# Folding a 512-point Fourier sum onto 257 and 255 frequencies in a transformer kernel

## The diff under test

The cosine is even and the sine odd about token 256, so tokens t and 512-t are added or subtracted before the transform. The evacuation of `if` now makes `fT` hold the 257 sums (tokens 0 and 256 alone) and the 255 differences: ScalarE copies the two end columns and the upper half, and VectorE adds and subtracts. `-fa` multiplies the sums by the cosines alone and the differences by the sines alone, in four groups of four 128-column matmuls, and a fifth group for token 256 (one output partition, `f_mid`). `dft` computes, for each of 4 groups, 257 even frequencies (two matmuls of 257 columns and one with a single row) and 255 odd ones (two matmuls of 255 columns), and its evacuation adds and subtracts them to give all 512. `if` and `dft` are now evacuated by ScalarE and VectorE together; the table read from memory is 640 x 512 instead of 512 x 1024, of which 384 rows are loaded.

```diff
@@ -77,10 +77,11 @@
         "eidx": full(np.arange(NE)), "gidx": full(np.arange(4)), "blk": full(np.arange(NOV)),
         "erow": full(EROWS * np.arange(NE)), "late": full(NE - LATE + np.arange(LATE)),
     }
-    t = np.arange(T)
-    angt = 2 * np.pi * (t[:, None] * t[None, :] % T) / T
-    return (np.concatenate([np.asarray(parts[n], np.float32) for n in CO], 1),
-            np.concatenate([np.cos(angt), np.sin(angt)], 1).astype(np.float32))
+    half = T // 2
+    angt = 2 * np.pi * (np.arange(half + P)[:, None] * np.arange(half + 1)[None, :] % T) / T
+    fold = np.concatenate([np.cos(angt), np.sin(angt)[:, 1:half]], 1)
+    fold[half + 1:] = 0
+    return np.concatenate([np.asarray(parts[n], np.float32) for n in CO], 1), fold.astype(np.float32)
 
 
 
@@ -127,9 +128,9 @@
     unit("iv", "A" * 8)
     unit("iq", "AAAA")
     unit("iz", "DDDD")
-    unit("if", "AAAA")
-    unit("-fa", "A" * 8)
-    unit("dft", "AAAA")
+    unit("if", "DDDD")
+    unit("-fa", "A" * 5)
+    unit("dft", "DDDD")
     unit("-gs", "DD")
     unit("-ot", "DDDD")
     unit("wp0", "")
@@ -358,7 +359,10 @@
         tbuf = at(116, 4).rearrange("p (b t) -> p b t", b=2)
         raw = at(184, 6)[:, 0:1320].rearrange("p (b y x) -> p b y x", b=2, y=10)
         rawc = at(190, 3)[:, 0:516].rearrange("p (b x) -> p b x", b=2)
-        fy = at(80, 16).rearrange("p (k q n) -> p k q n", k=KT, q=4)
+        fy = at(80, 8).rearrange("p (k r n) -> p k r n", k=2, r=2)
+        f_mid = at(88, 2)
+        HALF = T // 2
+        fold = at(120, 4).rearrange("p (c t) -> p c t", c=4)
         ktok = at(80, 12).rearrange("p (c h d) -> p c h d", c=6, h=H)
         vtok = at(92, 12).rearrange("p (c h d) -> p c h d", c=6, h=H)
         N_PE, N_ACT, N_DVE, N_POOL = delta_counts()
@@ -459,7 +463,7 @@
             if name in ("ik", "iv", "iq", "iz", "if"):
                 return k8, cols(a["w_in_2"][0], {"f": 0, "q": 512, "k": 1024, "v": 1536, "z": 2048}[name[1]])
             if name == "dft":
-                return k4, a["dft_t"].rearrange("(k p) n -> p k n", p=P)
+                return slot[:, 0:3 * T].rearrange("p (k n) -> p k n", k=3), a["dft_t"].rearrange("(k p) n -> p k n", p=P)
             if name[:2] == "wp":
                 return k8, cols(a["w_out_2"][0], 512 * h)
             if name[:3] == "mod":
@@ -658,22 +662,30 @@
 
             unit_evacuated(pe, "if")
             g0 = first_group["-fa"]
-            for k in range(KT):
-                for q in range(2):
-                    g = g0 + 2 * k + q
-                    evacuated(pe, g - 4)
-                    for i in range(2):
-                        l = nc.tensor.matmul(PB[g % 4][:, 256 * i:256 * i + 256], fT[:, 2 * q + i, k * P:(k + 1) * P],
-                                             C["dft"], start=True, stop=True)
-                    l.then_inc(sem("group_done"), 1)
+            for n, (k, r) in enumerate(((0, 0), (0, 1), (1, 0), (1, 1))):
+                evacuated(pe, g0 + n - 4)
+                for c in range(4):
+                    l = nc.tensor.matmul(PB[(g0 + n) % 4][:, P * c:P * c + P], fT[:, c, HALF * r + P * k:HALF * r + P * k + P],
+                                         C["dft"][:, P * r:P * r + P], start=True, stop=True)
+                l.then_inc(sem("group_done"), 1)
+            evacuated(pe, g0)
+            for c in range(4):
+                l = nc.tensor.matmul(PB[(g0 + 4) % 4][0:1, P * c:P * c + P], fT[:, c, HALF:HALF + 1], C["dft"][:, 0:P], start=True,
+                                     stop=True)
+            l.then_inc(sem("group_done"), 1)
             unit_evacuated(pe, "-fa")
             loaded(pe, "dft")
             g0 = first_group["dft"]
             for q in range(4):
-                pe_group(pe, g0 + q, PB[(g0 + q) % 4][:],
-                         [fy[:, k, q, P * r:P * r + P] for k in range(KT) for r in range(2)],
-                         [W["dft"][:, k, T * r:T * r + T] for k in range(KT) for r in range(2)])
-
+                b = PB[(g0 + q) % 4]
+                evacuated(pe, g0 + q - 4)
+                f = slice(P * q, P * q + P)
+                for k in range(2):
+                    nc.tensor.matmul(b[:, 0:HALF + 1], fy[:, k, 0, f], W["dft"][:, k, 0:HALF + 1], start=(k == 0), stop=False)
+                nc.tensor.matmul(b[:, 0:HALF + 1], f_mid[0:1, f], W["dft"][0:1, 2, 0:HALF + 1], start=False, stop=True)
+                for k in range(2):
+                    l = nc.tensor.matmul(b[:, HALF + 1:T], fy[:, k, 1, f], W["dft"][:, k, HALF + 1:T], start=(k == 0), stop=(k == 1))
+                l.then_inc(sem("group_done"), 1)
             unit_evacuated(pe, "dft")
             pe_delta(pe)
 
@@ -1019,19 +1031,21 @@
             for c in range(4):
                 g = first_group["if"] + c
                 act.wait_ge(sem("group_done"), g + 1)
-                nc.scalar.activation(fT[:, c], PB[g % 4][:], ACT.Copy).then_inc(sem("act_evac"), 1)
+                nc.scalar.activation(fT[:, c, 0:T:HALF], PB[g % 4][:, 0:T:HALF], ACT.Copy).then_inc(sem("fold_ends"), 1)
+                nc.scalar.activation(fold[:, c], PB[g % 4][:, HALF:T], ACT.Copy).then_inc(sem("fold_ends"), 1)
                 if c == 1:
                     for s in range(2):
                         act_decay(act, s, 0)
-            for i in range(8):
+            for i in range(5):
                 g = first_group["-fa"] + i
                 act.wait_ge(sem("group_done"), g + 1)
-                nc.scalar.activation(fy[:, i // 2, 2 * (i % 2):2 * (i % 2) + 2].rearrange("p q n -> p (q n)"),
-                                     PB[g % 4][:], ACT.Copy).then_inc(sem("act_evac"), 1)
+                dst, src = (fy[:, i // 2, i % 2], PB[g % 4][:]) if i < 4 else (f_mid[0:1], PB[g % 4][0:1])
+                nc.scalar.activation(dst, src, ACT.Copy).then_inc(sem("act_evac"), 1)
             for q in range(4):
                 g = first_group["dft"] + q
                 act.wait_ge(sem("group_done"), g + 1)
-                nc.scalar.activation(mixF[:, q], PB[g % 4][:], ACT.Copy).then_inc(sem("act_evac"), 1)
+                nc.scalar.activation(mixF[:, q, 0:T:HALF], PB[g % 4][:, 0:HALF + 1:HALF], ACT.Copy).then_inc(sem("fold_ends"), 1)
+                nc.scalar.activation(fold[:, q, 1:HALF], PB[g % 4][:, HALF + 1:T], ACT.Copy).then_inc(sem("fold_ends"), 1)
             for s in range(2):
                 act_row(act, s, 1)
             act_delta(act)
@@ -1216,6 +1230,16 @@
                 dve.wait_ge(sem("z_tanh"), c + 1)
                 STT(zT[:, c], tbuf[:, c % 2], 1.0, bank(g)[:], ALU.add, ALU.mult).then_inc(sem("dve_evac"), 1)
             dve_delta_first(dve, do)
+            for c in range(4):
+                dve.wait_ge(sem("fold_ends"), 2 * c + 2)
+                ps = PB[(first_group["if"] + c) % 4]
+                TT(fT[:, c, 1:HALF], ps[:, 1:HALF], fold[:, c, HALF - 1:0:-1], ALU.add)
+                TT(fT[:, c, HALF + 1:T], ps[:, 1:HALF], fold[:, c, HALF - 1:0:-1], ALU.subtract).then_inc(sem("dve_evac"), 1)
+            for q in range(4):
+                dve.wait_ge(sem("fold_ends"), 8 + 2 * q + 2)
+                ps = PB[(first_group["dft"] + q) % 4]
+                TT(mixF[:, q, 1:HALF], ps[:, 1:HALF], fold[:, q, 1:HALF], ALU.add)
+                TT(mixF[:, q, T - 1:HALF:-1], ps[:, 1:HALF], fold[:, q, 1:HALF], ALU.subtract).then_inc(sem("dve_evac"), 1)
             dve_delta(dve)
 
             of = oacc.rearrange("p k h d -> p (k h) d")
```

## What the kernel has to compute

```python
def fourier_mix(f):
    """Real part of the orthonormal 2-D DFT over (positions, group channels), per channel group."""
    b, t, _ = f.shape                                        # t = 512
    fg = f.astype(jnp.float32).reshape(b, t, F_GROUPS, F_GROUP_W)   # 4 groups of 128
    out = jnp.fft.fft2(fg, axes=(1, 3), norm='ortho').real
    return out.reshape(b, t, F_W).astype(f.dtype)

def mixer_output(f, o, z, onorm_g, w_out):
    b, t = f.shape[:2]
    o = (rmsnorm_2(o, onorm_g) * jax.nn.silu(z.reshape(b, t, DN_HEADS, DV))).astype(f.dtype)
    return jnp.concatenate([fourier_mix(f), o.reshape(b, t, V_W)], axis=-1) @ w_out
```

## Baseline

| | before |
|---|---|
| time, median of 3 runs | 2262.32 us (2259.25 to 2267.94) |
| the profiled execution: its own time | 2267.37 us |
| the profiled execution: its span | 2265.4 us |
| mean granted TensorE clock | 0.953 |
| TensorE busy | 2041.9 us (90%), 8157 instructions |
| TensorE weight loads | 1145.0 us (51%) |
| VectorE busy | 822.3 us (36%) |
| ScalarE busy | 298.8 us (13%) |
| GpSimd busy | 363.3 us (16%) |
| DMA | 427.69 MB, mean 189 GB/s |

### One profiled run, no edit

The page is one execution under the profiler, slowest core; times in us unless marked ns, Lnnn a source line. Parts: engine busy times, 40 slices in busy tenths (PEclk is TensorE's granted clock), DMA queues, the critical chain, the costliest instruction groups (busy, mean ns, idle before and its releaser), DMA issues.

```text
span 2265.4 us, 20850 instructions
## 1 busy us (share of the span) xinstructions
PE 2041.9 (90%) x8157; PEld 1145.0 (51%) x8157; DVE 822.3 (36%) x1426; ACT 298.8 (13%) x539; POOL 363.3 (16%) x393
## 2 busy tenths in 40 slices
PE   5999999999899999996999999999847988887476
PEld 3444334444447854785556489997423333332132
DVE  3488864020431231012684034545232323211124
ACT  2100000000210011003112243330200000000001
POOL 1343440000000000000000347640021111111020
PEclk9999999999999999998998999999969999998798
DMA  6221221312444444322010999316169999999894
GB/s 218 74 74 38 74 74 38 111 43 106 168 149 148 149 149 148 112 75 59 6 69 12 410 407 412 153 38 232 61 229 378 346 382 381 382 388 385 320 366 187
DMA packets 180891, 427.69 MB, mean 189 GB/s; under 512 B 9400, under 2 KB 26109, under 8 KB 180669
## 3 DMA queue, kind: packets, MB, share of 16 engines
q1 hardware_dynamic: 165536, 395.17, 47.3%
q0 software_dynamic: 8480, 22.95, 2.9%
q10 hardware_dynamic: 6781, 8.27, 1.2%
HBM read 337.93 MB, written 88.43 MB: 188 GB/s over the span
## 4 chain that ended last, share of the span: by engine, by line
PE 86%; issue 5%; DMA 4%; DVE 2%; ACT 1%; ACTq 1%; POOL 0%; DVEq 0%; SPq 0%; POOLq 0%
PE pb L565 52%; PE pb L1607 11%; PE pb L763 10%; PE pb L1621 5%; DMA arena<-in_w_gate_dram 3%; PE pb L2076 1%; PE pb L2088 1%; PE pb L1601 1%; PE pb L769 1%; PE pb L549 1%; DMA ldt<-in_log_dt_dram 0%; ACT arena L556 0%; PE pb L595 0%; PE pb L780 0%; PE pb L1614 0%
## 5 line engine op out<-in xcount | busy, mean ns | idle before, releaser
L565 PE MATMUL pb<-arena 128*128 128x512 f32 (+1 forms) x3264 | 1166.9, 519 | 9.2 <-DVE arena L2450 3.1
L565 PEld LDWEIGHTS pb<-arena 128*128 128x128 f32 x3264 | 619.2, 190 | 550.5 <-issue 507.8
L1607 PE MATMUL pb<-arena 128*64 128x512 f32 x1216 | 296.7, 643 | 65.7 <-issue 59.0
L1607 PEld LDWEIGHTS pb<-arena 128*64 128x64 f32 x1216 | 107.8, 148 | 248.1 <-issue 248.1
L763 PE MATMUL pb<-arena 128*128 128x128 f32 x2016 | 232.0, 277 | 0.9 <-DVE arena L1305 0.9
L763 PEld LDWEIGHTS pb<-arena 128*128 128x128 f32 x2016 | 229.1, 193 | 2.4 <-DVE arena L1305 1.3
L1478 POOL TENSOR_TENSOR arena<-arena,sm 128x512 f32<-128x512 f32 x12 | 12.3, 1040 | 944.8 <-DMA arena<-decay_rows 944.8
L1621 PE MATMUL pb<-arena 128*64 128x512 f32 x608 | 138.8, 597 | 19.9 <-issue 18.7
L1734 DVE TENSOR_TENSOR arena<-pb,sm 128x512 f32<-128x512 f32 x38 | 26.3, 692 | 306.5 <-PE pb L1601 306.5
L2496 DVE TENSOR_TENSOR arena<-pb,arena 128x256 f32<-128x256 f32 x32 | 13.6, 425 | 258.9 <-PE pb L565 258.9
L1557 POOL DMA_DIRECT2D expert_rows<-arena x68 | 35.0, 516 | 390.7 <-issue 345.0
(11 more groups left out here) (392 smaller groups left out, 1387.8 us busy)
## 6 DMA issues: line engine op xcount, KB each, us to landing
expert_rows<-arena SPq DMA_DIRECT2D x6, 12288.0 KB, 77.0
arena<-in_w_gate_dram SPq DMA_DIRECT2D x32, 2048.0 KB, 20.3
arena<-in_w_up_dram SPq DMA_DIRECT2D x32, 2048.0 KB, 19.0
arena<-in_w_down_dram SPq DMA_DIRECT2D x32, 2048.0 KB, 21.0
arena<-in_w_in_dram SPq DMA_DIRECT2D x16, 2048.0 KB, 8.0
arena<-in_w_ff_dram SPq DMA_DIRECT2D x16, 2048.0 KB, 7.8
arena<-in_w_mod_dram SPq DMA_DIRECT2D x12, 2048.0 KB, 12.5
arena<-in_w_out_dram SPq DMA_DIRECT2D x4, 2048.0 KB, 10.9
```

Source lines behind the costliest of these rows:

```text
L565: l = nc.tensor.matmul(o, lhs[i], rhs[i], start=(i == 0), stop=(i == n - 1))
L1607: l = nc.tensor.matmul(PB[2 + s][64 * h:64 * h + 64, :].rearrange("p (g n) -> p g n", g=2), XG[s][:, k % 4, 64 * (k // 4):64 * (k // 4) + 64],
```

## On the chip

New time over old: 0.9917, so faster.

| | before | after |
|---|---|---|
| time, median of 4 runs | 2262.64 us (2259.25 to 2267.94) | 2245.06 us (2242.88 to 2246.92) |
| the profiled execution: its own time | 2267.37 us | 2246.92 us |
| the profiled execution: its span | 2265.4 us | 2244.9 us |
| mean granted TensorE clock | 0.953 | 0.955 |
| TensorE busy | 2041.9 us | 2023.2 us |

The ratio of after to before is 0.9917, with a 95% interval of 0.9903 to 0.9930: the change took off 17.6 us by the medians, and between 16 and 22 us by the interval. The time lies in the forecast range.

The account below looks back on a forecast made before the run. TensorE was taken to bound the kernel where the change acts and through the delta rule; savings of 19.0 + 2.7 less 1.8 for evacuations made about 20 us, giving 2242 us, 0.9% faster, range 2234 to 2252.

Parts of the forecast that it names:

- TensorE sets the end through this stage: From the last projection matmul to the delta rule, TensorE was taken as the limit, with 36.9 us before the change.
- A token-sum group becomes 1281 columns: Token sums: two instructions per matmul at 0.85 ns a column, 2.2 us a group, 8.7 us for four instead of 27.75.
- The channel transform takes 40 instructions: Channel transform before the token sums: 20 matmuls, 40 instructions of 0.113 us, 4.5 us instead of 7.19.
- The evacuations add 0.9 us, twice: After the last projection and token-sum groups, TensorE waits 1.5 us for ScalarE and VectorE instead of 0.61.
- About 20 us in sum: Whole stage up to the delta rule: 19.0 + 2.7 - 1.8 = about 20 us saved.
- Nothing swallows it afterwards: After the stage: TensorE stays busy through the delta rule, which starts and ends earlier; later weight loads are released by its steps.
- The way to a slower end: Waits and narrow matmuls lower the clock here and in the delta rule's first 18 us: 2273 us; slower end given 0.02.

## Looking back

### Why the prediction was right, and the term that was mis-sized

The main cause of the 17.6 us is the columns that TensorE no longer streams on the path between the projection and the delta rule. The token sums fell from 27.75 to 10.48 us and the channel transform from 7.19 to 4.82. With five dead 512-column matmuls per group put back into the changed kernel, and nothing else undone, the token sums took 27.65 us again and the kernel 2263.95 us beside 2264.45 for the kernel before (ratio 0.999, interval 0.9974 to 1.0007): the gain was gone. The mechanism forecast was the one that acted; the one term that was clearly mis-sized, the single-row matmul, and a smaller one of the other sign, the evacuations, are told below.

Point by point:

- *TensorE sets the end through this stage.* Right. The stage from the last projection matmul to the delta rule was put at 36.9 us and lasted 36.93; after the change it lasted 18.55.
- *A token-sum group becomes 1281 columns, two instructions each, at 0.85 ns, 2.2 us, and four take 8.7 us; the odd widths and the single-row matmul at the ordinary rate.* This is the term that was mis-sized, by 1.8 us: the four groups took 10.48. The widths of 257 and 255 do go at the ordinary rate (0.87 us for four instructions of 257). The single-row matmul doesn't. TensorE loses 0.2 us on going from 128 rows to one and 0.2 us on going back; at both places the weight load starts together with its matmul, where loads among matmuls of 128 rows start 0.2 us ahead. With that one matmul made 128 rows high, and the same columns, a group fell from 2.56 to 2.16 us and the four to 8.93. The remaining 0.2 us is the start of the first group, whose first weight load starts with its matmul too (1.14 us for a piece that takes 0.87 in the later groups).
- *The channel transform takes 40 instructions of 0.113 us, 4.5 us.* It took 4.82, right to 0.3 us.
- *The evacuations add 0.9 us, twice.* They added 0.63 us, twice: 1.28 us for a chain of two copies and two VectorE operations where the old copy and its hand-off took 0.65. The sum of the single durations was too high, since on either engine the second operation starts before the first has ended: the 0.17 us copy of two columns holds up the next one by only 0.07 us, and the second of the two VectorE operations ends 0.34 us after the first, though each takes 0.41 to 0.42.
- *About 20 us in sum.* The stage gave 18.4: 20.0, less 1.8 for the token sums, less 0.3 for the channel transform, plus 0.5 for the evacuations.
- *Nothing swallows it afterwards.* Right for the delta rule: up to the output projection it took 258.11 us before and 258.10 after, though it now runs 20 us longer beside DMA engines at full share (they are busy until about 1435 us in both traces). Behind it, the first piece of the output projection lost 1.9 us to the clock in the trace of the changed kernel (next point), and what follows was 1.2 us shorter. The profiled spans differ by 20.5 us rather than 18.4, since in that execution the stage happened to begin 2.8 us earlier; the medians differ by 17.6.
- *The way to a slower end, a fall of the granted clock.* It did not come in the place that was feared: the clock was 1.00, the 2.4 GHz level, through the Fourier stage, with waits of 1.3 us on either side of it, and through the delta rule up to some 10 us before the output projection. There it fell to 0.50, the 1.2 GHz level, before as well as after. In the kernel before it was back 0.9 us ahead of the output projection, in the changed one some 4 us into it, so the first 64 matmul instructions took 29.64 us instead of 27.73. The changed kernel with the columns put back took 27.73 again, the one with the full-height matmul 29.98; why the clock returns earlier or later was not tested.

One thing stays open. When three of the eight token-sum matmuls were kept in the kernel before and five left out, the stage shrank by 17.2 us in the trace but the time only by 14.0 by the medians, or 12.2 by the ratio (8 to 16 by its interval). The delta rule took 258.1 us there too, so it lost nothing. From the output projection to the end that trace has 700.4 us, against 697.0 before and 693.8 to 698.5 in three kernels that compute the same as before; the excess lies behind the expert routing. It may be scatter, or the routing, whose input the left-out terms change; that was not told apart, and where the untraced executions lost their time isn't known.

The price of the switch to one row is shown by the runs above. The Trainium skill, on its page TensorEngine Tiling (Array Packing), section Tiling Modes, says that changing the tiling mode drains TensorE. The traces agree with it, if a single row counts as another mode: 0.2 us a switch here. The Trainium skill's page TensorE: Matmul & The Clock Gate, section Why this matters for your kernels, has a single matmul of 32 rows take the same time as one of 128. No run here has 32 rows, so the statement itself is not tested. With one row, between matmuls of 128, the time is not the same once the switches are counted: 0.83 us (0.63, and 0.20 more in the next piece) against 0.43 for the same columns at 128 rows.

### What to carry to other kernels

A symmetry that shortens a TensorE sum (here from 4096 to 1281 columns a group, since both the tokens and the frequencies are folded) pays by the columns it saves, less what the remainder costs, where the profile shows TensorE on the path before, in and after the stage and nothing else near to becoming the limit; read that from the stage's own rows. Price a new evacuation chain as work that TensorE waits for, but only at the places where it does wait, here twice. When folding leaves a remainder of one row, make it a matmul of full height with a zero-padded table instead, and clear the other rows of the second operand: it streams the same columns and spares two switches. Here that took the token sums from 10.48 to 8.93 us in the trace, too little to show in the time of the whole kernel.

### What the runs showed of the hardware that was not expected

- A float32 matmul with one row between matmuls of 128 rows costs 0.4 us beyond its columns, 0.2 us at each switch; its weight load, and the next one, start with their matmuls and not ahead of them (weight-load idle time of 0.33 us before each).
- The part behind the delta rule, with the expert stage, scatters by several microseconds for one and the same computation: 697.0, 697.8, 693.8 and 698.5 us in four traces. A gain or loss of a few microseconds can't be read from single executions of this kernel; stage by stage in the trace it can, since the delta rule repeats to within 0.03 us (258.09 to 258.12 in all five traces).
- The granted clock fell to 0.50 near the end of the delta rule in all five traces, where 32 matmul instructions of one column each are followed by a wait for VectorE (2.5 to 3.4 us). It was back before the output projection in three of them and 4 to 5 us into it in two, and there the same 64 matmul instructions took 29.64 and 29.98 us instead of 27.73.
